# One core, a two-layer hybrid decoder trunk: queries and keys projected by token, heads after the first conv set, conv branch ahead of the attention branch

### What is the reference?

```python
h = rmsnorm(x, norm_mix_g[l])
proj = h @ w_in[l]
q, k, v, c_b, c_c, c_u, g_attn, g_conv = jnp.split(proj, split_idx, axis=-1)   # 512 x 6, 1024 x 2 columns
...
attn = diff_attention(q1, q2, k1, k2, v, rel_bias, lam)      # 4 heads, softmax minus lam * softmax
attn = rmsnorm(attn, subln_g[l], SUBLN_EPS) * (1.0 - lambda_init)
y_attn = attn.reshape(B, T, ATTN_W) @ w_branch_attn[l]
y_conv = (c_b * causal_depthwise_conv(c_c * c_u, conv_w[l])) @ w_branch_conv[l]
merged = jax.nn.sigmoid(g_attn) * y_attn + jax.nn.sigmoid(g_conv) * y_conv
x = x + merged @ w_out[l]
```

### What was edited?

Queries and keys become by-token sets like all other columns: eight units in place of eight quarters, with rstd applied in token order, so the rstd matmul and the sums of the two halves go. Each of the two sets is then shuffled to channels; queries are copied once more by ScalarE, keys are read by TensorE where they land. The heads begin one set later, after the first conv set, so that one gate set fewer stands between the last head and the branches. The squares of the heads' norm are taken head by head, and the conv's input product moves into the last head. The branch products take the conv branch for all columns first, then the attention branch (their code on ScalarE and VectorE is reordered likewise and left out below, as are declarations).

```diff
-                for j in range(2):
-                    quarter(w_in, l, j * COLS, 0)
-                by_token(w_in, l, VALUE_COL, range(0, 2))
-                for j in range(2):
-                    quarter(w_in, l, j * COLS, 1)
-                for n in range(2):
-                    quarter(w_in, l, QK_W, n)
-                by_token(w_in, l, VALUE_COL, range(2, KT // VK))
-                for n in range(2):
-                    quarter(w_in, l, QK_W + COLS, n)
+                for units in (range(0, 2), range(2, KT // VK)):
+                    for col in (QUERY_COL, KEY_COL):
+                        by_token(w_in, l, col, units)
+                by_token(w_in, l, VALUE_COL)
                 for col in CONV_COLS:
                     by_token(w_in, l, col)
                 for g in range(GATE_SETS):
                     by_token(w_in, l, GATE_COL + gate_tile(g) * P)
...
+            def heads_back(back_at, from_dram, back_sems):
+
+                for j in range(2):
+                    cols = slice(j * PAIR * SEQ, (j + 1) * PAIR * SEQ)
+                    pool.dma_start(back_at[:, cols], from_dram[:, cols]).then_inc(back_sems[j], 16)
+
+            def shuffle_heads(layer):
+
+                for j in range(2):
+                    half_written(query_dram, j)
+                for j in range(2):
+                    half_written(key_dram, j, back, key_out)
+                pool.wait_ge(set_out, sets_out.now)
+                heads_back(query_raw, query_dram, query_back)
+                pool.wait_ge(key_out, 2 * 16 * QUARTERS * layer)
+                heads_back(key_raw, key_dram, key_back)
+
             def shuffle_mixer(layer):
 
+                shuffle_heads(layer)
                 if layer == 1:
                     lam_made()
...
@@ -894,9 +891,9 @@
             for l in range(DEPTH):
                 ffn(P_NEXT, P_MIX, first=l == 0)
 
-                def set_of_tokens(*needs):
-
-                    units_done.add(GU_UNITS)
+                def set_of_tokens(*needs, units=GU_UNITS):
+
+                    units_done.add(units)
                     wait(act, (used, units_done.now), (acc_summed, sets.now + ACCS), (set_turned, 2 * turned_sets.now),
                          *needs)
                     turned_sets.add()
@@ -908,24 +905,28 @@
                 next_units(P_MIX)
                 hi()
                 hi()
-                units_done.add(2)
-                copy_acc(3)
-                hi()
-                copy_acc(1)
-                hi()
-                hi()
-                copy_acc(2)
-                hi()
-                hi()
-                units_done.add(2)
-                wait(act, (used, units_done.now), (rstd_ready, norm.now))
+                hi()
+                set_of_tokens((rstd_ready, norm.now), units=6)
+                hi()
+                hi()
+                set_of_tokens(units=2)
+                for _ in range(4):
+                    hi()
+                units_done.add(GU_UNITS)
+                wait(act, (used, units_done.now))
                 if l == 0:
                     act.wait_ge(rows_stored, 16)
                 for t in range(QT):
                     nc.scalar.activation(v_tok[:, t, :], score[:, t, :], ACT.Copy,
                                          scale=rstd_tok[:, t:t + 1]).then_inc(v_scaled, 1)
                 hi()
-                copy_acc(2)
+                for j in range(2):
+                    wait(act, (query_back[j], 16 * (l + 1)))
+                    nc.scalar.copy(in_quarters(queries[:, j * PAIR:(j + 1) * PAIR, :]),
+                                   set_by_channel(query_raw)[:, j]).then_inc(query_ready, 1)
+                hi()
+                hi()
+                set_of_tokens()
                 have_table(ACT.Exp)
                 if l == 0:
                     act.wait_ge(lam_summed, 1)
...
-                    set_of_tokens((proj_ready, 4 * (l + 1)))
+                    set_of_tokens()
                     wait(act, (prob_turned, head.now))
                     nc.scalar.copy(prob_t[:, :], prob_t_ps).then_inc(prob_copied, 1)
                     wait(act, (pv_done, head.now))
                     nc.scalar.copy(attn[:, h:h + 1].rearrange("p o t d -> p (o t) d"), pv_ps).then_inc(pv_read, 1)
 
-                layers.add()
-                hi()
-                hi()
-                wait(act, (pv_read, head.now + 1))
-                for h in range(N_HEADS):
+                    wait(act, (pv_read, head.now + 1))
                     for t in range(QT):
                         n = h * QT + t
-                        last = nc.scalar.activation(part[:, n // 2, (n % 2) * V_DIM:(n % 2 + 1) * V_DIM],
-                                                    attn[:, h, t, :], ACT.Square, accum_out=attn_sq[:, n:n + 1])
-                last.then_inc(attn_squared, 1)
-                hi()
-                hi()
+                        last = nc.scalar.activation(attn_junk[:, n, :], attn[:, h, t, :], ACT.Square,
+                                                    accum_out=attn_sq[:, n:n + 1])
+                    last.then_inc(attn_squared, 1)
+
+                layers.add()
                 wait(act, (attn_ms_ready, layers.now))
                 nc.scalar.activation(attn_inv[:, :], attn_ms[:, :],
                                      ACT.Abs_reciprocal_sqrt).then_inc(attn_inv_ready, 1)
-                set_of_tokens()
-
                 hi()
                 wait(act, (attn_rstd_ready, layers.now))
                 for h in range(N_HEADS):
@@ -1381,45 +1362,41 @@
             for l in range(DEPTH):
                 ffn(0.5, P_NEXT, P_MIX, l, first=l == 0)
 
-                def turn_set():
+                def turn_set(to=set_turned_at):
 
                     turned_sets.add()
                     wait(dve, (set_by_token, QT * turned_sets.now))
                     dve.sem_inc(acc_summed, 1)
                     sets.add()
...
                     for j in range(2):
-                        wait(dve, (set_out, sets_out.now))
+                        if to is set_turned_at:
+                            wait(dve, (set_out, sets_out.now))
                         nc.vector.transpose(
-                            set_turned_at[j].rearrange("p (b m n) -> p b m n", b=QUARTERS, m=QT * PAIR),
+                            to[j].rearrange("p (b m n) -> p b m n", b=QUARTERS, m=QT * PAIR),
                             set_tok[:, j].rearrange("p k t (b n) -> p b (k t) n", b=QUARTERS)).then_inc(set_turned, 1)
-                    sets_out.add(2 * 16 * QUARTERS)
-
-                def projected(n, summed):
-
-                    nc.vector.tensor_tensor(proj[:, at(n * PAIR), :], summed, wide(rstd[:, :]),
-                                            ALU.mult).then_inc(proj_ready, 1)
+                    if to is set_turned_at:
+                        sets_out.add(2 * 16 * QUARTERS)
 
                 next_units(0.5, P_MIX)
-                nc.vector.tensor_tensor(rstd_rows[:, :, :], ident[:, :].unsqueeze(1).to_broadcast([P, QT, P]),
-                                        rstd_tok[:, :].unsqueeze(2).to_broadcast([P, QT, P]),
-                                        ALU.mult).then_inc(rstd_masked, 1)
-                lo()
-                if l == 0:
-                    dve.wait_ge(bias_stored, 16)
-                first_sum = sum_acc()
-                lo()
-                wait(dve, (rstd_spread, l + 1))
-                own(nc.vector.tensor_scalar(rstd[:, :], rstd_ps, float(D_MODEL), None, ALU.mult))
-                projected(0, first_sum)
-                projected(1, sum_acc())
-                lo()
-                lo()
-                projected(2, sum_acc())
-                lo()
-                lo()
-                lo()
-                projected(3, sum_acc())
+                lo()
+                lo()
+                turn_set()
+                lo()
+                lo()
+                turn_set(back)
+                for _ in range(7):
+                    lo()
+                turn_set()
                 dve.wait_ge(bias_loaded, 32)
+                def conv_product():
+
+                    wait(dve, (conv_back[1], 16 * (l + 1)), (conv_back[2], 16 * (l + 1)))
+                    for j in range(2):
+                        last = nc.vector.tensor_tensor(
+                            in_quarters(conv_in[:, j * PAIR:(j + 1) * PAIR, :]), set_by_channel(conv_raw[1])[:, j],
+                            set_by_channel(conv_raw[2])[:, j], ALU.mult)
+                    last.then_inc(conv_in_ready, 1)
+
                 for h in range(HEAD_ITERS):
                     head.add()
 
...
@@ -1445,10 +1422,11 @@
                             out=prob[:, a:b], in0=expo[:, 0, a:b], scalar=row_inv[:, t, 0:1], in1=expo[:, 1, a:b],
                             op0=ALU.mult, op1=ALU.subtract)
                     last.then_inc(prob_ready, 1)
-                    lo()
-                    lo()
-                    if h < HEAD_ITERS - 1:
```

(149 more changed lines are left out.)

47 lines of the change are left out of this document (14 added, 33 removed).

### Where does the old version spend its time?

One profiled execution on the slowest core, in us unless ns is written; L12 is line 12 of the kernel. 1 busy time (PEld: TensorE's weight loads), 2 busy tenths in 40 slices (PEclk: granted clock), 3 DMA queues, 4 the chain that ended last, 5 costly groups with the idle time before them and its releaser, 6 DMA issues.

```text
span 1066.6 us, 15528 instructions
## 1 busy us (share of the span) xinstructions
PE 1059.2 (99%) x5008; PEld 886.6 (83%) x5008; DVE 696.3 (65%) x893; ACT 586.0 (55%) x861; POOL 231.1 (22%) x423
## 2 busy tenths in 40 slices
PE   9999999999999999999999999999999999999997
PEld 7888888888899888888888888888888988888886
DVE  5666655667797666665566666556777875666654
ACT  7555544556775654454455554445657756445453
POOL 0444312003440022230102222010134300222200
PEclk9999999999999999999999999999999999999999
DMA  8988787657796588876668777675578976887852
GB/s 258 274 241 241 240 275 247 199 176 242 247 323 217 180 246 244 240 240 221 215 200 255 237 244 241 207 230 182 176 240 273 315 227 186 251 242 243 245 193 79
DMA packets 181030, 246.23 MB, mean 231 GB/s; under 512 B 18964, under 2 KB 126272, under 8 KB 180976
## 3 DMA queue, kind: packets, MB, share of 16 engines
q1 hardware_dynamic: 162640, 198.82, 59.3%
q0 software_dynamic: 17936, 46.21, 14.3%
q10 hardware_dynamic: 400, 0.51, 0.1%
HBM read 222.13 MB, written 23.34 MB: 230 GB/s over the span
## 4 chain that ended last, share of the span: by engine, by line
PE 99%; DMA 0%; DVE 0%; ACT 0%; issue 0%; DVEq 0%
PE acc L1608 21%; PE acc L1609 21%; PE acc L1610 21%; PE acc L1697 7%; PE acc L1699 7%; PE acc L1700 7%; PE acc L1627 3%; PE acc L1636 2%; PE acc L1631 1%; PE mixed L1631 1%; PE acc L1584 1%; PE score L1631 1%; PE score L1609 1%; PE score L1608 1%; PE score L1610 1%; PE mixed L1659 1%
## 5 line engine op out<-in xcount | busy, mean ns | idle before, releaser
L1067 DVE TENSOR_TENSOR w_lo<-raw,w_hi 128x1024 fp32r<-128x1024 f32 x376 | 457.2, 1222 | 290.7 <-ACT w_hi L662 288.8
L662 ACT CAST w_hi<-raw 128x1024 fp32r<-128x1024 f32 x375 | 391.3, 1049 | 383.2 <-PE acc L1610 240.4
L1608 PE MATMUL acc<-w_hi,xm 128*128 128x512 f32 x912 | 357.0, 391 | 0.0
L1610 PE MATMUL acc<-w_lo,xm 128*128 128x512 f32 x912 | 355.0, 389 | 0.0
L1609 PE MATMUL acc<-w_hi,xm 128*128 128x512 f32 x912 | 354.9, 389 | 0.0
L1608 PEld LDWEIGHTS acc<-w_hi,xm 128*128 128x128 f32 x912 | 171.2, 188 | 36.0
L1610 PEld LDWEIGHTS acc<-w_lo,xm 128*128 128x128 f32 x912 | 171.2, 188 | 35.5
L1609 PEld LDWEIGHTS acc<-w_hi,xm 128*128 128x128 f32 x912 | 171.2, 188 | 34.9
L512 POOL DMA_DIRECT2D hid_scratch<-by_token_at x176 | 96.3, 553 | 311.2 <-DVE by_token_at L1184 309.3
L1697 PE MATMUL acc<-w_hi,hm 128*128 128x512 f32 x354 | 137.4, 388 | 0.0
L1699 PE MATMUL acc<-w_hi,hm 128*128 128x512 f32 x354 | 137.3, 388 | 0.0
(11 more groups left out here) (183 smaller groups left out, 875.4 us busy)
## 6 DMA issues: line engine op xcount, KB each, us to landing
raw<-in_ffn_w_gate_dram SPq DMA_DIRECT2D x176, 256.0 KB, 3.1
raw<-in_ffn_w_up_dram SPq DMA_DIRECT2D x176, 256.0 KB, 3.5
raw<-in_ffn_w_down_dram SPq DMA_DIRECT2D x176, 256.0 KB, 3.4
raw<-in_w_in_dram SPq DMA_DIRECT2D x160, 256.0 KB, 3.2
hid_scratch<-by_token_at POOLq DMA_DIRECT2D x176, 64.0 KB, 3.1
part<-hid_scratch POOLq DMA_DIRECT2D x44, 256.0 KB, 3.4
raw<-in_w_out_dram SPq DMA_DIRECT2D x32, 256.0 KB, 3.8
gate_scratch<-acc_lo POOLq DMA_DIRECT2D x64, 64.0 KB, 3.3
```

The lines of the kernel that those rows point to most:

```text
L662: nc.scalar.copy(w_hi[:, s, 0:tiles, :], raw[:, s, 0:tiles, :]).then_inc(hi_split, 1)
L1067: nc.vector.tensor_tensor(w_lo[:, s, 0:tiles, :], raw[:, s, 0:tiles, :], w_hi[:, s, 0:tiles, :], ALU.subtract).then_inc(lo_split, 1)
L1608: nc.tensor.matmul(s[:, t, :], xh, wh[:, k], start=not u and not k, stop=False, skip_group_check=True)
L1610: mm = nc.tensor.matmul(s[:, t, :], xh, wl[:, k], start=False, stop=(u, k) == (GU_UNITS - 1, GK - 1), skip_group_check=True)
```

### How long did it take before?

| of the profiled execution | value |
|---|---|
| its own time | 1068.49 us |
| span | 1066.6 us |
| granted TensorE clock, mean | 1.0 of full speed |
| TensorE (PE) busy | 1059.2 us, 99% |
| VectorE (DVE) busy | 696.3 us, 65% |
| ScalarE (ACT) busy | 586.0 us, 55% |
| GpSimd (POOL) busy | 231.1 us, 22% |
| DMA, mean | 231 GB/s |
| chain that ended last | PE 99% |
| two by-token units of the values, layer 0 (212.84 to 218.29) | 5.45 us |
| last value product of the heads read by ScalarE, layer 0 (L952) | 278.80 |
| first branch matmul, layer 0 (L1631) | 308.58 |

### What happened to the run time?

Run time went up by 0.76%.

The kernel after takes 1076.66 us (median of 6 runs, 1075.63 to 1078.40) against 1069.16 us (6 runs, 1068.66 to 1069.34) before: a ratio of 1.0076, 95% interval 1.0065 to 1.0086, 7.5 us slower. The profiled execution took 1075.92 us.

What follows compares the result with a forecast made beforehand. TensorE was taken to bound the kernel, busy for 99% of the span. About 4 us of stall in a layer, 8 us in all, against 2 us saved, gave 1075 us, with 8 chances in 10 for 1068 to 1080.

Steps and rivals of the forecast that it cites:

- The two late weights: Behind the last head: one unit's rounding 2.5 us late, the last gate unit's remainder another 2 to 3 us late.
- its margin of 3 us: After the last value product, the next remainder had been ready about 3 us early; norm steps of about 3 us use that.
- some overlap: Between the last head and the branches: after it, the late weights make about 4 us of stall in a layer.
- The gain: In queries, keys and values: by-token units save about 0.4 us, the rstd matmul 0.59; about 1 us in a layer.
- The strongest other side: Instructions overlap more than counted and no stall remains: 2 us earlier, at 1067; faster by over 0.2% had chance 0.08.
- the ring of four weights: Part of the strongest other side: this ring absorbs all the lateness of weights, and the kernel ends at 1067.
- The shuffles: Query and key shuffles have a dozen us until the heads and should hide.

Runs made afterwards that it cites:

- the shortened chain: Kernel after, with the conv started inside the last head, taps between the norm's steps, conv product and roundings moved ahead: 1076.79 us, ratio 1.0078 to the kernel before.

### Why was the prediction right?

**The main cause.** The changed kernel is 7.5 us slower because TensorE runs dry twice in each layer, 2.17 and 2.50 us in the first one, waiting for the remainders of two gate weights; the mixer loses 4.8 us in a layer and gains 1.05. The change put one gate set fewer behind the heads, seven units of matmul instead of eleven, and left the work of ScalarE, VectorE and GpSimd there in nearly the same program order, with the weights behind it. With that order alone changed on those three engines, and every matmul of the change kept, the kernel took 1066.12 us, 2.2 us under the 1068.30 us of the kernel before, with no wait of TensorE in the mixer.

**Which way, and why.** Forecast were 1075 us and stalls behind the last head; 1076.66 us were measured. The two late weights were named ahead: the one whose rounding stands behind the norm's table load and the 2.45 us of scaling, estimated 2.5 us late and 2.17 us measured, and the last gate unit's, behind the taps, the transpose and the conv product, estimated 2 to 3 us late and 2.50 measured. The unit before the first of them was said to use up its margin of 3 us; its remainder was ready at 293.39, 0.5 us before its unit started (293.86).

**The term that was a little small.** The prediction added 2.5 us and 2 to 3 us, and took 4 us a layer for both after some overlap. The two gaps of layer 0 came to 4.67 us, within that sum without overlap. Taken from the whole mixer, which is 3.78 us longer in spite of the 1.05 us gained, 4.8 us were lost in a layer, 9.6 us in two against 8 forecast: nearly all of the 1.7 us by which the forecast was short. In layer 1 the clock, which the prediction did not count, was at half for some 3 us behind the first stall; in the profiled execution that hid behind the second stall and cost nothing, which is luck for the number.

**The gain.** About 1 us in a layer was forecast from by-token units in place of quarters and from the rstd matmul. The stretch of queries, keys and values became 1.05 us shorter, and the rearranged kernel gained 1.07 us in each layer. The strongest other side, 1067 us with all of the stalls absorbed, was therefore within a microsecond of what can be reached, but the ring of four weights did not absorb them with the program order as it was: it took another order on three engines.

**The shuffles.** That queries and keys hide their way through DRAM was right: GpSimd started to fetch the keys back at 224.90, and the first scores started at 236.44 without a wait. With the heads put back ahead of the first conv set, the scores waited 1.7 us for the keys in one layer and 1.4 us for the queries in the other.

**What the prediction did not see.** It counted two late weights as two costs. They are two places of one chain: from ScalarE's read of the last head at 288.57 to the last gate weight's remainder at 309.36 the chain that ended last ran over ScalarE and VectorE alone, and the first gap was not on it. With the second weight's remainder made first, its stall went and 1.7 us at the first branch product and 1.1 and 1.9 us at the output products came (1079.17 us); with the first weight rounded first, its stall shrank from 2.0 to 0.9 us and moved one unit on, and a clock at half in layer 1 took back what layer 0 had gained (1076.60 us); with both in time and the conv started earlier, the wait for the attention's way through DRAM stood ahead of the third conv unit's weights, 2.92 us in one layer (1076.79 us); with that moved too, a gate set's transfers stood behind the same way, 7.46 us for VectorE (1072.03 us). Only with these transfers ahead as well did the time fall below the kernel before. The new branch order gives the attention four conv units of time, but the program order of ScalarE and VectorE made no use of it: the attention's remainder still stood ahead of the third conv unit's weights. The Trainium skill, "Perfetto Trace Analysis", section "Optimization Strategy", advises to look for the gap on the busiest engine and the semaphore behind it, and to make that dependency start sooner or finish faster. The traces agree on where to look; by the runs, starting one of them sooner handed most of the wait to the next until the whole chain fitted.

### What carries over to other kernels?

When work is moved away from behind a long side chain, count what the other engines still have to do there against what the busiest engine has left, before anything else: here 19 us of matmul (seven units of 2.72) stood against a chain that ended 23 us after the last head (288.57 to 311.6). Steps that can wait, such as the attention's rounding here, and transfers that wait for another transfer belong behind the weights and transfers that the busiest engine needs first: the rounding moved back brought 1076.79 to 1072.03 us, the transfers turned round 1072.03 to 1066.12 us. Moving one weight ahead by itself only pushed the next step back (1079.17 and 1076.60 us). When a stall disappears without the time moving, look for it at the next step in the same program order before looking for a new cause.

### What did the runs show of the hardware that was not expected?

After the stall of 2.01 us in layer 1 of the kernel after, the granted clock fell to 0.50 (1.2 GHz) for some 3 us, and matmuls of 512 columns started 0.43 us apart instead of 0.23 (829.83 to 833.19). In the five traces with stalls of such length, six stalls of layer 1 (1.93 to 2.92 us) were each followed by such a fall, and four of layer 0 (2.01 to 2.40 us) by none. The Trainium skill, "TensorE: Matmul & The Clock Gate", section "What's actually happening", says that the gate follows how busy the engine has lately been; the fall behind a stall agrees, and what tells the layers apart no run here shows. Some of the kernels that stalled spread more: 1075.08 to 1083.34 us with the heads early and 1074.70 to 1080.54 us with the shortened chain, against 1065.87 to 1067.40 us with no stall; with the second weight rounded first it was only 1075.68 to 1076.82 us. The slowest execution with the heads early also had the lowest mean clock of its four (0.995, against 0.997 and 0.998), but 1077.48 us at 0.995 and 1080.54 us at 0.996 with the shortened chain do not follow the clock, so that the clock makes this spread is not shown.
